# A transformer block on eight cores: modulation and weights loaded in another order, tiles in another order, x loads on another queue

## The chip, the cores and the metric

One Trainium2 chip, eight NeuronCores, all running the same program on different data. A core has a matrix engine (PE, TensorE), a vector engine (DVE), an activation engine (ACT), a general engine (POOL, GpSimd) and a sequencer that only issues transfers (SP). Each works through its own instructions in order, and semaphores make one wait for another. Transfers are issued from SP, ACT or POOL and run on 16 DMA engines of the core. The metric is the device time of the slowest core in microseconds.

## The reference

A transformer block with a batch of 4, 8192 tokens of width 1024. The six modulation vectors come from the conditioning vector `c`; the first two enter the first norm, the third scales the attention branch's result, and the rest do the same for the expert layer.

```python
mod = c @ ada_w[l] + ada_b[l]
sh1, sc1, g1, sh2, sc2, g2 = jnp.split(mod, N_MOD, axis=-1)
h = rmsnorm(x, norm1_g[l]) * (1.0 + sc1[:, None]) + sh1[:, None]
proj = h @ w_in[l]                       # 1024 x 4608
p_a, q, k, v, gate_a, gate_b = jnp.split(proj, splits, axis=-1)
y_a = spatial_gating_mixer(p_a, ...) @ w_branch_a[l]
y_b = moba_attention(rotary(q), rotary(k), v) @ w_branch_b[l]
merged = jax.nn.sigmoid(gate_a) * y_a + jax.nn.sigmoid(gate_b) * y_b
x = x + g1[:, None] * (merged @ w_out[l])
h = rmsnorm(x, norm2_g[l]) * (1.0 + sc2[:, None]) + sh2[:, None]
x = x + g2[:, None] * hierarchical_moe(h, ...)   # 32 experts, 2 per token
return rmsnorm(x, final_norm_g)
```

## The kernel before

Two cores share one batch element. Each has 4096 "own" tokens, for which it computes everything, and needs K and V of the 4096 "other" tokens too. Stages are divided by barriers, at which every engine waits for all engines and all transfers.

**Modulation** (lines from 300 on). POOL issues the loads of `ada_w` in four quarters of 1536 columns, cast from float32 to bf16 on the way, into two buffers; behind the first quarter's matmuls it issues the third quarter, `w_in` in eight pieces of 128 rows, `w_ba`, and then the last quarter. PE multiplies in twelve pieces of 512 columns (eight matmuls and one for the bias each), ACT copies to `mod`. Two DVE products make G1 and G2 from the vectors `norm1_g` and `norm2_g`. Then a barrier.

**Projection.** 64 tiles of 128 tokens, in the order other, other, own, own for each of 16 pairs. `NORM(n)` loads the x tile and the rotary table from POOL's queue, squares and sums on DVE (`RSTD`), takes the power on POOL, scales with G1 on DVE and adds SH1 on POOL to give `hb`. `HEAD(n)` does the projections: K and V for every tile; for own tiles also Q, the two gelu parts and four pieces of gates, each 512 columns, eight matmuls. Three PSUM buffers `pP` rotate. V goes out from SP right behind its projection, the second gate GB at the end of `HEAD`. `HTR(n+1)` transposes the next tile's `hb` near the end. `TAIL(n)` gives up to five pieces (K transposed and stored; query against block means; masks and gating transposes; branch product, stored as GA; queries transposed and stored as QT), which are put between the projections of `HEAD(n+1)`; an other tile has fewer places for them and does the rest at its end. The loop is `NORM(n+2)`, `TAIL(n)`, `HEAD(n+1)`, and that is the order of instructions on each engine. So on DVE the norm of tile n+2 stands ahead of the rotary of tile n+1, and SP and POOL reach an x load only behind what `HEAD(n)` gave them. Buffers of x and rotary tables are two each.

**Attention** follows with exponentials on ACT, while POOL and SP convert expert weights to bf16. **Output projection**: POOL clears `zt`, SP stores it 32 times (1 MB each) into the expert buffer `XS_d`, then a pipeline over 32 tiles runs S1 (branch product with gate, DVE), S2 (output product, GT1, x1 stored from SP), S3 (second norm with G2 and SH2) and S4 (router). POOL's addition that writes `x1` needs the store of two tiles earlier to have landed. Then dispatch, experts, and the **last stage**, which gathers, scales with GT2, norms and multiplies by `gfin`.

`fw.dma(queue, ...)` issues a transfer on the named engine; before it, that engine waits for the buffer's earlier readers and writers. `fw.op` does the same for instructions. Every instruction of one helper has the helper's line in the profile.

Of the kernel before, what the change touches and what calls it, by code (L numbers as in the profile page):

```python
# [6 lines left out]
F32 = mybir.dt.float32  # L7
# [162 lines left out]
def build(debug=False, upto=99):  # L170
# [54 lines left out]
    with ExitStack() as gs:  # L225
      try:
# [60 lines left out]
        mod = SB(gs, "mod", [128, 6144], F32); b_mod = Buf()  # L287
        gfin = SB(gs, "gfin", [128, 1024], F32); b_gfin = Buf()
# [6 lines left out]
        fw.dma("sp", gfin[:], final_g.partition_broadcast(128), writes=[b_gfin])  # L295
# [6 lines left out]
        win = SB(wst, "win", [128, 8, 4608], BF16); b_win = [Buf() for _ in range(8)]  # L302
        wba = SB(wst, "wba", [128, 4, 1024], BF16); b_wba = Buf()
        with ExitStack() as ph:
            adaw = [SB(ph, "adaw%d" % i, [128, 8, 1536], BF16) for i in range(2)]; b_adaw = [Buf(), Buf()]
            adab = SB(ph, "adab", [1, 6144], BF16); b_adab = Buf()
            c_sb = SB(ph, "c_sb", [128, 8], F32); b_csb = Buf()
            cT = SB(ph, "cT", [128, 8, 128], BF16); b_cT = Buf()
            ng = SB(ph, "ng", [128, 2048], F32); b_ng = Buf()
            pm = [PS(ph, "pm%d" % i, [128, 512], F32) for i in range(2)]; b_pm = [PBuf(), PBuf()]  # L310
            fw.dma("sp", c_sb[:], c_pk, writes=[b_csb])
            adv = ada_w.rearrange("(kc p) f -> p kc f", p=128)

            def load_ada(q):
                fw.dma("pool", adaw[q % 2][:], adv[:, :, q * 1536:(q + 1) * 1536], writes=[b_adaw[q % 2]])
            load_ada(0)
            load_ada(1)
            fw.dma("pool", adab[:], ada_b, writes=[b_adab])
            fw.dma("sp", ng[:, 0:1024], norm1_g.partition_broadcast(128), writes=[b_ng])
            fw.dma("sp", ng[:, 1024:2048], norm2_g.partition_broadcast(128), writes=[b_ng])  # L320
            for kc in range(8):
                CP("dve", cT[:, kc, :], c_sb[:, kc:kc + 1].to_broadcast([128, 128]), r=[b_csb], w=[b_cT])
            for n in range(12):
                q = n // 3
                p = pm[n % 2]; bp = b_pm[n % 2]
                c0 = (n % 3) * 512
                for kc in range(8):
                    MM(p[:, :], cT[:, kc, :], adaw[q % 2][:, kc, c0:c0 + 512], start=(kc == 0), stop=False,
                       r=[b_cT, b_adaw[q % 2]], w=[bp], sig=False)
                MM(p[:, :], ones_bf[0:1, :], adab[0:1, n * 512:(n + 1) * 512], start=False, stop=True,  # L330
                   r=[b_onesbf, b_adab], w=[bp])
                CP("act", mod[:, n * 512:(n + 1) * 512], p[:, :], r=[bp], w=[b_mod])
                if n % 3 == 2 and q + 2 < 4:
                    load_ada(q + 2)
                if n == 2:
                    for kc in range(8):
                        fw.dma("pool", win[:, kc, :], w_in[kc * 128:(kc + 1) * 128, :], writes=[b_win[kc]])
                    fw.dma("pool", wba[:], w_ba.rearrange("(kc p) f -> p kc f", p=128), writes=[b_wba])
            STT(G1, G1, 1.0, ng[:, 0:1024], ALU.add, ALU.mult, r=[b_mod, b_ng], w=[b_mod])
            STT(G2, G2, 1.0, ng[:, 1024:2048], ALU.add, ALU.mult, r=[b_mod, b_ng], w=[b_mod])  # L340
            fw.barrier()

        chk(1)
        with ExitStack() as ph:
# [12 lines left out]
            junk = SB(ph, "junk", [128, 1024], BF16); b_junk = Buf()  # L357
# [21 lines left out]
            vn1 = SB(ph, "vn1", [128, 512], F32); b_vn1 = Buf()  # L379
# [13 lines left out]
            pSV = pQ; b_pSV = b_pQ  # L393

# [15 lines left out]
            def proj(c0):  # L410
                i = pcnt[0] % NPB
                pcnt[0] += 1
                hj = hpar[0]
                for kc in range(8):
                    MM(pP[i][:, :], hT[hj][:, kc, :], win[:, kc, c0:c0 + 512], start=(kc == 0), stop=(kc == 7),
                       r=[b_hT[hj], b_win[kc]], w=[b_pP[i]], sig=(kc == 7))
                return pP[i], b_pP[i]
# [20 lines left out]
            tiles = []  # L438
            for i in range(NPAIR):
                for own in (False, True):  # L440
                    for tt in range(2):
                        tiles.append((i, own, tt))
            NT = len(tiles)

            def NORM(n):
                i, own, tt = tiles[n]
                j = n % 2
                row = (2 * i + tt) * 128
                xs_, rs_ = (x_own, rot_own) if own else (x_oth, rot_oth)
# [3 lines left out]
                STT(t32[:], xt[j][:], ss[:, 2:3], G1, ALU.mult, ALU.mult, r=[b_xt[j], b_ss, b_mod], w=[b_t32])  # L453
                TT("pool", hb[j][:], t32[:], SH1, ALU.add, r=[b_t32, b_mod], w=[b_hb[j]])

            def HEAD(n, fills=()):
# [141 lines left out]

        wst.close()
# [134 lines left out]
        with ExitStack() as ph:  # L734
# [39 lines left out]

            pc = [0]
# [32 lines left out]
            def S2b(ot):  # L808
                j = ot % 2
                for g in range(2):  # L810
                    k_ = pc[0] % 2; pc[0] += 1
                    for kc in range(8):
# [3 lines left out]
                       r=[b_pP[k_], b_mod], w=[b_t32b])  # L816
# [3 lines left out]
            def S3(ot):  # L820
                j = ot % 2
                RSTD(x1[j][:], b_x1[j], ss, b_ss, 1024)
                STT(t32c[:], x1[j][:], ss[:, 2:3], G2, ALU.mult, ALU.mult, r=[b_x1[j], b_ss, b_mod], w=[b_t32c])
                TT("pool", h2[j][:], t32c[:], SH2, ALU.add, r=[b_t32c, b_mod], w=[b_h2[j]])
# [235 lines left out]
        with ExitStack() as ph:  # L1060
# [26 lines left out]
            def Fb(ot):  # L1087
                j = ot % 2; q = ot % 4
                TT("dve", t3[j][:], t2[j][:], GT2, ALU.mult, r=[b_t2[j], b_mod], w=[b_t3[j]])
# [12 lines left out]

            load_f(0)
# [92 lines left out]
```

How the kernel before makes its waits and increments, by code:

```python
    def _wait(self, eng, deps):  # L90
        for k, (sem, val) in deps.items():
            if eng.waited.get(k, 0) < val:
                eng.h.wait_ge(sem, val)
                eng.waited[k] = val
                eng.n_instr += 1
# [22 lines left out]
    def op(self, engname, fn, reads=(), writes=(), signal=True):  # L118
        eng = self.engs[engname]
        self._wait(eng, self._deps(eng, reads, writes))
        ins = fn(eng.h)
        eng.n_instr += 1
        if signal:
            ins.then_inc(eng.sem, 1)
            eng.cnt += 1
            ev = (eng.sem, eng.cnt)
            eng.pending = False
        else:
            ev = (eng.sem, eng.cnt + 1)
            eng.pending = True
        self._update(ev, reads, writes, engname)
# [1 line left out]
    def dma(self, qname, out, in_, reads=(), writes=(), indirect=None):  # L133
        eng = self.engs[qname]
        deps = self._deps(eng, reads, writes)
        ring = self.rings[qname]
        slot = ring[self.dma_i[qname] % len(ring)]
        self.dma_i[qname] += 1
        if slot[1] > 0:
            k = id(slot[0])
            if k not in deps or deps[k][1] < slot[1]:
                deps[k] = (slot[0], slot[1])
        self._wait(eng, deps)
        if indirect is None:
            ins = eng.h.dma_start(out=out, in_=in_)
        else:
            ins = eng.h.indirect_dma_start(out=out, in_=in_, **indirect)
        eng.n_instr += 1
        slot[1] += 16
        ins.then_inc(slot[0], 16)
        self._update((slot[0], slot[1]), reads, writes)
```

## Time and profile before

| | |
|---|---|
| median of 3 runs | 4640.83 us (4636.76 to 4643.37) |
| profiled execution, span of the slowest core | 4628.0 us (cores: 4582.4 to 4628.0) |
| PE, ACT, DVE, POOL busy | 68%, 43%, 32%, 22% of the span |
| first K projection | 198.98 us |
| output projection begins | about 2620 us |
| chain that ended last | PE 34%, DMA 27%, issue 11%, DVE 9% |

The span runs from the first to the last instruction of the slowest core; the page gives no other time for that execution, and the median of the timed runs is 12.8 us above it. Shares over the whole span mix stages with different limits: the start loads weights, the projection alternates between engines, attention is led by ACT, the experts by DMA. The page's slices show this; a change in one stage is read from that stage's own timeline. In a timeline each line gives start, length, engine and line, operation, and in brackets how long the engine was idle before it and what ended that.

### The profile page before, as it was taken

To read this page: it belongs to the slowest core of one execution; us is meant where nothing else is said; L and a number is where in the kernel's file an instruction comes from. 1 tells how busy PE (TensorE), PEld (TensorE's weight loads), DVE (VectorE), ACT (ScalarE), POOL (GpSimd) and SP (SyncE) were. 2 spreads that over 40 slices of the span, in tenths; PEclk is the share of its full clock that TensorE was granted. 3 is DMA by queue.
4 is the path that set the end of the run, shared out by engine and by line. 5 is a ranking of instruction groups with operands and counts; after the bars stand their busy time and mean duration, and the time that the engine had idled before them with its cause. 6 is when DMAs were issued, how large, how long until landed. Compare 5 with 4: busy or idle time off the path is not lost.

```text
span 4628.0 us, 81729 instructions; the slowest of 8 cores (4582.4 to 4628.0 us)
## 1 busy us (share of the span) xinstructions
PE 3170.1 (68%) x26420; PEld 1976.4 (43%) x26420; DVE 1465.0 (32%) x3316; ACT 1972.5 (43%) x3602; POOL 1031.2 (22%) x1084
## 2 busy tenths in 40 slices
PE   2388788888846988888888726666308888889700
PEld 0144444444423545455455313333206666667600
DVE  0255555655521111111011113334502222222266
ACT  0044444444426989889889601111102222222232
POOL 0133333333310000010001103333251112222244
PEclk8698999999978999999899867777559999999955
DMA  8522222222247899989888683343169999993487
GB/s 144 107 83 84 89 78 87 88 77 85 87 99 146 175 218 200 189 182 197 192 191 187 180 291 125 126 138 124 41 222 318 325 318 323 325 328 128 140 282 260
DMA packets 327296, 807.35 MB, mean 174 GB/s; under 512 B 154130, under 2 KB 162978, under 8 KB 281506
## 3 DMA queue, kind: packets, MB, share of 16 engines
q0 software_dynamic: 75040, 367.17, 33.1%
q1 hardware_dynamic: 220610, 351.06, 22.9%
q10 hardware_dynamic: 31232, 83.90, 5.8%
q8 instruction: 223, 3.65, 0.3%
q14 instruction: 191, 1.56, 0.1%
HBM read 663.71 MB, written 316.67 MB: 212 GB/s over the span
## 4 chain that ended last, share of the span: by engine, by line
PE 34%; DMA 27%; issue 11%; DVE 9%; POOL 6%; ACT 6%; SPq 3%; another core or an unknown queue 2%; ACTq 1%; DVEq 0%; POOLq 0%
DMA vsb<-V_d 8%; PE pP L237 7%; DMA xs<-XS_d 7%; PE pG L237 6%; PE pS L237 5%; PE pO L237 5%; PE pPc L237 4%; PE pY L237 4%; SPq L145 3%; DMA WB_d<-cv 2%; DMA yhi<-Y_d,idx_all 2%; DMA xt<-x_oth 2%; ACT pTt L243 2%; DVE kr L252 2%
## 5 line engine op out<-in xcount | busy, mean ns | idle before, releaser
L243 ACT ACTIVATE pTt<-pS 128x512 bf16<-128x512 f32 (+1 forms) x2176 | 1082.1, 691 | 114.8 <-PE pS L237 107.6
L237 PE MATMUL pS<-qta,kta 96*128 96x256 bf16 (+1 forms) x4352 | 847.1, 280 | 87.0 <-DMA qta<-QT_d 77.3
L237 PE MATMUL pO<-vsb,pTt 128*128 128x65 bf16 x8576 | 650.7, 196 | 165.3 <-POOL pTt L252 147.5
L237 PE MATMUL pP<-win,hT 128*128 128x512 bf16 x2816 | 682.6, 396 | 46.0 <-ACT hT L247 24.1
L237 PEld LDWEIGHTS pO<-vsb,pTt 128*128 128x128 bf16 x8576 | 470.6, 99 | 567.6 <-issue 511.7
L237 PEld LDWEIGHTS pP<-win,hT 128*128 128x128 bf16 x2816 | 277.5, 103 | 373.7 <-issue 112.7
L237 PEld LDWEIGHTS pS<-qta,kta 96*128 96x128 bf16 x4352 | 287.9, 100 | 90.3 <-issue 88.3
L252 DVE TENSOR_TENSOR pTt<-pTt,tri_bf 128x128 bf16<-128x128 bf16 x128 | 28.7, 224 | 896.7 <-ACT pTt L243 896.6
L237 PE MATMUL pY<-wd,hidT 128*128 128x512 bf16 x1024 | 268.1, 405 | 35.8 <-ACT xT L247 20.7
L252 POOL TENSOR_TENSOR pTt<-pTt,tri_bf 128x128 bf16<-128x128 bf16 x128 | 53.7, 420 | 998.3 <-DVE pTt L252 998.2
L237 PE MATMUL pG<-xT,wg 128*128 128x256 bf16 x2048 | 267.0, 274 | 3.3 <-DMA wg<-WB_d,widx 3.3
L237 PE MATMUL pG<-xT,wu 128*128 128x256 bf16 x2048 | 266.2, 273 | 1.5 <-DMA wu<-WB_d,widx 1.5
L247 ACT CAST h2b<-h 128x1024 bf16<-128x1024 f32 x32 | 33.5, 1045 | 531.9 <-POOL h L252 531.9
L243 ACT ACTIVATE sg<-pG 128x256 f32<-128x256 f32 x256 | 98.4, 384 | 373.6 <-PE pG L237 325.7
L240 PE MATMUL pH<-ident_f,h 128*128 128x128 f32 x256 | 62.1, 424 | 268.1 <-POOL h L252 268.1
L240 PE MATMUL pX<-ident_bf,xs 128*128 128x128 bf16 x1024 | 81.8, 239 | 228.5 <-DMA xs<-XS_d 228.4
L237 PEld LDWEIGHTS pG<-xT,wg 128*128 128x128 bf16 x2048 | 225.3, 113 | 18.4 <-issue 3.5
L237 PEld LDWEIGHTS pG<-xT,wu 128*128 128x128 bf16 x2048 | 224.8, 113 | 2.4 <-issue 1.9
L252 DVE TENSOR_TENSOR hidT<-sg,pG 128x256 bf16<-128x256 f32 x256 | 107.8, 421 | 352.7 <-ACT sg L243 341.6
L252 POOL TENSOR_TENSOR x<-t32b,xtc 128x1024 f32<-128x1024 f32 x32 | 94.7, 2958 | 423.7 <-DVE t32b L252 341.5
L240 PEld LDWEIGHTS pX<-ident_bf,xs 128*128 128x128 bf16 x1024 | 76.1, 150 | 235.8 <-issue 235.8
L252 POOL TENSOR_TENSOR hb<-t,mod 128x1024 bf16<-128x1024 f32 x64 | 150.0, 2344 | 107.9 <-DVE rtmp L252 104.7
(203 smaller groups left out, 4187.8 us busy)
## 6 DMA issues: line engine op xcount, KB each, us to landing
WB_d<-cv SPq DMA_DIRECT2D x96, 1024.0 KB
Y_d<-ysb SPq DMA_DIRECT2D x128, 512.0 KB
cv<-w_gate POOLq DMA_DIRECT2D x32, 1024.0 KB
cv<-w_up POOLq DMA_DIRECT2D x32, 1024.0 KB
cv<-w_down POOLq DMA_DIRECT2D x32, 1024.0 KB
XS_d<-zt SPq DMA_DIRECT2D x32, 1024.0 KB
xs<-XS_d ACTq DMA_DIRECT2D x64, 512.0 KB
xt<-x_oth POOLq DMA_DIRECT2D x32, 512.0 KB
```

Source lines behind the costliest of these rows:

```text
L145: ins = eng.h.dma_start(out=out, in_=in_)
L237: fw.op("pe", lambda e: e.matmul(o, lhsT=lhsT, rhs=rhs, start=start, stop=stop), r, w, sig)
L240: fw.op("pe", lambda e: e.transpose(out=o, in_=i, identity=ident), r, w, sig)
L243: fw.op("act", lambda e: e.activation(out=o, in_=i, func=func, **kw), r, w)
L247: fw.op("act", lambda e: e.copy(out=o, in_=i), r, w)
L252: fw.op(eng, lambda e: e.tensor_tensor(out=o, in0=a, in1=b, op=op), r, w)
```

## The change

The phase that computed the whole modulation and its barrier go. `ada_w` is cut into twelve pieces of 512 columns. The first four (SH1 and the factor of G1) are loaded first, into the place of two column groups of `w_in` and into two buffers `adx`; then the column groups of `w_in` for K, V and Q, and behind the four modulation steps the rest of `w_in` (now loaded by groups of 512 columns instead of 128 rows), `w_ba` and two more pieces. The other eight modulation steps run before tiles 12, 14, ... 26, with the loads of later pieces behind them. The six vectors have a buffer record each. The tiles come in another order: six other tiles, then two own and two other in turn, and six own at the end. x tiles and rotary tables are loaded from SP instead of POOL, the first two ahead of everything. The product for G2 moves to the output projection, with its load behind the zero stores; `gfin` is loaded in the last stage. `vn1` shares the buffer of `vg`, and an unused buffer goes.

```diff
@@ constants
-        mod = SB(gs, "mod", [128, 6144], F32); b_mod = Buf()
-        gfin = SB(gs, "gfin", [128, 1024], F32); b_gfin = Buf()
+        mod = SB(gs, "mod", [128, 6144], F32); b_modc = [Buf() for _ in range(6)]
...
-        fw.dma("sp", gfin[:], final_g.partition_broadcast(128), writes=[b_gfin])
@@ the phase of its own that computed the modulation goes; in its place buffers and functions
-        win = SB(wst, "win", [128, 8, 4608], BF16); b_win = [Buf() for _ in range(8)]
+        win = SB(wst, "win", [128, 8, 4608], BF16); b_win = [Buf() for _ in range(9)]
...
-            for n in range(12):
...
-                CP("act", mod[:, n * 512:(n + 1) * 512], p[:, :], r=[bp], w=[b_mod])
...
-            STT(G1, G1, 1.0, ng[:, 0:1024], ALU.add, ALU.mult, r=[b_mod, b_ng], w=[b_mod])
-            STT(G2, G2, 1.0, ng[:, 1024:2048], ALU.add, ALU.mult, r=[b_mod, b_ng], w=[b_mod])
-            fw.barrier()
+        ada_home = [(win[:, :, 3584:4096], b_win[7]), (win[:, :, 4096:4608], b_win[8]),
+                    (adx[0][:], b_adx[0]), (adx[1][:], b_adx[1])]
...
+        def load_ada(n):
+            t_, b_ = ada_buf(n)
+            fw.dma("pool", t_, adv[:, :, n * 512:(n + 1) * 512], writes=[b_])
+            fw.dma("pool", bias_home(n)[0][0:1, :], ada_b[:, n * 512:(n + 1) * 512], writes=[bias_home(n)[1]])
+
+        def load_win(g):
+            fw.dma("pool", win[:, :, g * 512:(g + 1) * 512], w_iv[:, :, g * 512:(g + 1) * 512], writes=[b_win[g]])
+
+        def ada_mm(n, p, bp):
+            t_, b_ = ada_buf(n)
             for kc in range(8):
...
+                MM(p[:, :], cT[:, kc, :], t_[:, kc, :], start=(kc == 0), stop=False, r=[b_cT, b_], w=[bp], sig=False)
+            MM(p[:, :], ones_bf[0:1, :], bias_home(n)[0][0:1, :], start=False, stop=True, r=[b_onesbf, bias_home(n)[1]], w=[bp])
+            CP("act", mod[:, n * 512:(n + 1) * 512], p[:, :], r=[bp], w=[b_modc[n // 2]])
@@ projection stage
-            vn1 = SB(ph, "vn1", [128, 512], F32); b_vn1 = Buf()
+            vn1, b_vn1 = vg, b_vg
...
+            load_ada(0)
+            load_ada(1)
+            load_ada(2)
+            load_ada(3)
+            load_win(3)
+            load_win(4)
+            load_win(2)
...
-            tiles = []
+            LEAD = 3
+            tiles = [(i, False, tt) for i in range(LEAD) for tt in range(2)]
             for i in range(NPAIR):
-                for own in (False, True):
-                    for tt in range(2):
-                        tiles.append((i, own, tt))
+                tiles += [(i, True, tt) for tt in range(2)]
+                if i + LEAD < NPAIR:
+                    tiles += [(i + LEAD, False, tt) for tt in range(2)]
...
-            def NORM(n):
-                i, own, tt = tiles[n]
+            def NORM(n, load=True):
                 j = n % 2
-                row = (2 * i + tt) * 128
-                xs_, rs_ = (x_own, rot_own) if own else (x_oth, rot_oth)
-                fw.dma("pool", xt[j][:], xs_[row:row + 128, :], writes=[b_xt[j]])
-                fw.dma("pool", rot[j][:], rs_[row:row + 128, :], writes=[b_rot[j]])
+                if load:
+                    XLOAD(n)
...
+            def XLOAD(n):
...
+                fw.dma("sp", xt[j][:], xs_[row:row + 128, :], writes=[b_xt[j]])
+                fw.dma("sp", rot[j][:], rs_[row:row + 128, :], writes=[b_rot[j]])
...
-            NORM(0)
-            NORM(1)
+            fw.dma("sp", GAt[:], norm1_g.partition_broadcast(128), writes=[b_GAt])
+            XLOAD(0)
+            XLOAD(1)
+            for q in range(4):
+                ada_step(q)
+            STT(G1, G1, 1.0, GAt[:], ALU.add, ALU.mult, r=[b_modc[1], b_GAt], w=[b_modc[1]])
+            for g in (0, 1, 5, 6, 7, 8):
+                load_win(g)
+            fw.dma("pool", wba[:], w_ba.rearrange("(kc p) f -> p kc f", p=128), writes=[b_wba])
+            load_ada(4)
+            load_ada(5)
+            NORM(0, False)
+            NORM(1, False)
             HEAD(0)
             for n in range(NT):
+                if 12 <= n < 28 and n % 2 == 0:
+                    q = 4 + (n - 12) // 2
+                    ada_step(q)
+                    if q + 2 < 12:
+                        load_ada(q + 2)
                 if n + 2 < NT:
                     NORM(n + 2)
@@ output projection, behind the loop of 32 zero stores
+            fw.dma("sp", t32a[:], norm2_g.partition_broadcast(128), writes=[b_t32a])
+            STT(G2, G2, 1.0, t32a[:], ALU.add, ALU.mult, r=[b_modc[4], b_t32a], w=[b_modc[4]])
@@ last stage, ahead of its first load
+            gfin = SB(ph, "gfin", [128, 1024], F32); b_gfin = Buf()
+            fw.dma("sp", gfin[:], final_g.partition_broadcast(128), writes=[b_gfin])
```

## Rows read from the trace of the kernel before

**Rows 1.** Timeline of the start, PE, DVE and POOL: start, length, instruction, idle before it.
```profile
33.90 3.57 PE L237 MATMUL pm<-adaw,cT 128*128 128x512 bf16 x8 [33.90 <-DMA adaw<-ada_w]
...
52.53 0.58 PE L237 MATMUL pm<-adab,ones_bf 1*128 1x512 bf16 x1 [15.06 <-DMA adab<-ada_b]
...
61.72 4.28 POOL L145 DMA_DIRECT2D win<-w_in  x8
...
190.08 1.23 DVE L264 SCALAR_TENSOR_TENSOR junk_g<-xt 128x1024 bf16<-128x1024 f32 x1 [4.02 <-DMA xt<-x_oth]
...
198.98 5.29 PE L237 MATMUL pP<-win,hT 128*128 128x512 bf16 x16 [1.25 <-ACT hT L247]
```

**Rows 2.** Busy time by stretch: PE, PEld, DVE, ACT, POOL, clock, DMA share, GB/s.
```profile
300.00:1300.00 1000.00, 825.21 (x4621) 435.63 (x4620) 568.34 (x1469) 416.07 (x622) 308.82 (x339) 0.92 0.27 84
```

**Rows 3.** Waits, projection stage: waiter, releaser, us in total, times, longest.
```profile
DVE junk_g L264 <- DMA xt<-x_oth: 109.7, 31, 6.6
...
DVE junk_g L264 <- DMA xt<-x_own: 78.5, 16, 5.3
```

**Rows 4.** Timeline of a cycle of four tiles, DVE, PE and ACT.
```profile
457.12 1.22 DVE L264 SCALAR_TENSOR_TENSOR junk_g<-xt 128x1024 bf16<-128x1024 f32 x1 [3.53 <-DMA xt<-x_oth]
...
482.06 1.23 DVE L264 SCALAR_TENSOR_TENSOR junk_g<-xt 128x1024 bf16<-128x1024 f32 x1 [3.30 <-DMA xt<-x_oth]
...
496.67 1.22 DVE L264 SCALAR_TENSOR_TENSOR junk_g<-xt 128x1024 bf16<-128x1024 f32 x1
...
500.70 2.58 DVE L252 TENSOR_TENSOR kr<-rtmp 128x64 f32<-128x64 f32 x2
...
504.97 1.89 PE L237 MATMUL pP<-win,hT 128*128 128x512 bf16 x8 [1.36 <-ACT hT L247]
...
508.12 1.23 DVE L264 SCALAR_TENSOR_TENSOR junk_g<-xt 128x1024 bf16<-128x1024 f32 x1 [4.84 <-DMA xt<-x_own]
...
516.29 0.63 ACT L243 ACTIVATE QA<-qr 128x512 bf16<-128x512 f32 x1 [4.22 <-DVE qr L252]
...
527.71 1.23 DVE L264 SCALAR_TENSOR_TENSOR junk_g<-xt 128x1024 bf16<-128x1024 f32 x1 [3.50 <-DMA xt<-x_oth]
```

**Rows 5.** Timeline and one stretch of the output projection, SP, DVE, POOL.
```profile
2621.57 109.14 SPq L145 DMA_DIRECT2D XS_d<-zt  x32
...
2626.59 0.69 DVE L252 TENSOR_TENSOR t32a<-pPc,gbt 128x512 f32<-128x512 f32 x1 [6.04 <-PE pPc L237]
...
2670.69 0.69 DVE L252 TENSOR_TENSOR t32b<-pPc,mod 128x512 f32<-128x512 f32 x1 [0.76 <-PE pPc L237]
...
2730.86 2.91 SPq L145 DMA_DIRECT2D X_d<-x  x2
...
2743.31 2.34 POOL L252 TENSOR_TENSOR x<-t32b,xtc 128x1024 f32<-128x1024 f32 x1 [82.30 <-DMA X_d<-x]
...
2621.00:2744.00 123.00, 33.12 (x158) 16.52 (x158) 18.97 (x26) 6.62 (x9) 9.50 (x6) 0.61 1.03 343
```

**Rows 6.** Timeline of POOL in the cycle of rows 4.
```profile
452.73 0.60 POOL L145 DMA_DIRECT2D xt<-x_oth  x1
...
477.90 0.60 POOL L145 DMA_DIRECT2D xt<-x_oth  x1
...
489.45 0.58 POOL L145 DMA_DIRECT2D xt<-x_own  x1
...
504.08 0.58 POOL L145 DMA_DIRECT2D xt<-x_own  x1
```

**Rows 7.** Timeline of SP's own queue in the cycle of rows 4.
```profile
455.02 0.32 SPq L145 DMA_DIRECT2D GB_d<-sgb  x1
...
481.84 0.32 SPq L145 DMA_DIRECT2D GB_d<-sgb  x1
...
497.70 0.32 SPq L145 DMA_DIRECT2D QT_d<-qtas  x1
...
501.93 0.32 SPq L145 DMA_DIRECT2D V_d<-vb  x1
```

More of the change, by code:

```diff
@@ new lines, in build @@
+        mst = ExitStack()
+        adab = [SB(mst, "adab%d" % i, [1, 512], BF16) for i in range(2)]; b_adab = [Buf(), Buf()]
+        adx = [SB(mst, "adx%d" % i, [128, 8, 512], BF16) for i in range(2)]; b_adx = [Buf(), Buf()]
+        c_sb = SB(mst, "c_sb", [128, 8], F32); b_csb = Buf()
+        cT = SB(mst, "cT", [128, 8, 128], BF16); b_cT = Buf()
+        fw.dma("sp", c_sb[:], c_pk, writes=[b_csb])
+        adv = ada_w.rearrange("(kc p) f -> p kc f", p=128)
+        w_iv = w_in.rearrange("(kc p) f -> p kc f", p=128)
@@ L356, in build @@
             rot, b_rot = D2("rot", [128, 128], F32)
-            junk = SB(ph, "junk", [128, 1024], BF16); b_junk = Buf()
             ss = SB(ph, "ss", [128, 8], F32); b_ss = Buf()
@@ L393, in build, with bias_home @@
             pSV = pQ; b_pSV = b_pQ
+            def bias_home(n):
+                return (krb[n % 2], b_krb[n % 2]) if n in (2, 3) else (adab[n % 2], b_adab[n % 2])
+            load_ada(0)
[5 more added lines that the diff above has]
+            load_win(2)
+            for kc in range(8):
+                CP("dve", cT[:, kc, :], c_sb[:, kc:kc + 1].to_broadcast([128, 128]), r=[b_csb], w=[b_cT])
             fw.dma("sp", wsp_f[:], w_sp.rearrange("g t s -> t g s"), writes=[b_wspf])
@@ L583, in TAIL, with ada_step @@
                 return [p1, p2, p3, p4, p5] if own else [p1]
-            NORM(0)
-            NORM(1)
+            def XLOAD(n):
+                i, own, tt = tiles[n]
+                j = n % 2
+                row = (2 * i + tt) * 128
+                xs_, rs_ = (x_own, rot_own) if own else (x_oth, rot_oth)
+                fw.dma("sp", xt[j][:], xs_[row:row + 128, :], writes=[b_xt[j]])
+                fw.dma("sp", rot[j][:], rs_[row:row + 128, :], writes=[b_rot[j]])
+            def ada_step(n):
+                k = pcnt[0] % NPB
+                pcnt[0] += 1
+                ada_mm(n, pP[k], b_pP[k])
+            fw.dma("sp", GAt[:], norm1_g.partition_broadcast(128), writes=[b_GAt])
[11 more added lines that the diff above has]
+            NORM(1, False)
             HEAD(0)
             for n in range(NT):
+                if 12 <= n < 28 and n % 2 == 0:
[3 more added lines that the diff above has]
+                        load_ada(q + 2)
                 if n + 2 < NT:
@@ L597, in build @@
             fw.barrier()
+        mst.close()
         wst.close()
@@ L822, in S3 @@
                 RSTD(x1[j][:], b_x1[j], ss, b_ss, 1024)
-                STT(t32c[:], x1[j][:], ss[:, 2:3], G2, ALU.mult, ALU.mult, r=[b_x1[j], b_ss, b_mod], w=[b_t32c])
-                TT("pool", h2[j][:], t32c[:], SH2, ALU.add, r=[b_t32c, b_mod], w=[b_h2[j]])
+                STT(t32c[:], x1[j][:], ss[:, 2:3], G2, ALU.mult, ALU.mult, r=[b_x1[j], b_ss, b_modc[4]], w=[b_t32c])
+                TT("pool", h2[j][:], t32c[:], SH2, ALU.add, r=[b_t32c, b_modc[3]], w=[b_h2[j]])
                 CP("act", h2b[:], h2[j][:], r=[b_h2[j]], w=[b_h2b])
```

45 lines of the change are left out of this document (8 added, 37 removed).

## Prediction

> **What bounds the kernel now.** I read the page's forty slices first, to see in which slices PE, DVE or DMA runs full, then the stretch of the span that each edit touches, and there the timelines of single engines: what an instruction waited for stands at its end. The edits touch three places: the start, the projection stage from the first K projection on, and the first tiles of the output projection after 2620 us.
>
> The start is bound by weight loading. The first quarter of the modulation weights is in use at 33.90 us and the second, with the bias, at 52.53, so 3.1 MB of bf16, read as 6.3 MB of float32, came in 18.6 us, 338 GB/s. POOL had issued all of the input weights by 66, in front of the last quarter of the modulation weights. The first norm begins only at 190.08 and the first K projection at 198.98 [rows 1].
>
> In the projection stage no engine is full: PE is busy for 825 of 1000 us and DMA for 0.27 [rows 2]. The DVE waits 188 us for x tiles [rows 3], and this wait sets the pace. The norm of tile n+2 stands in the DVE's order ahead of the rotary of tile n+1, so a late x tile holds up the rotary, then the gating and masks, then the PE. A cycle of two own and two other tiles takes 70.6 us (457.12 to 527.71 in [rows 4]).
>
> After 2620 SP zeroes the expert buffer with 32 stores; it issues the last near 2730.7, and the store of the first x1 tile, right behind, holds POOL until 2743.31 [rows 5].
>
> **The change part by part.** Durations are of the profiled execution, span 4628.0 us; the sum is then laid on the median, 4640.8, which is 12.8 more.
>
> *Start.* Four 512-column pieces (SH1 and G1, 8.4 MB read) come first, SP loads some 2.8 MB beside them. Before, 7.9 MB (6.3 and SP's 1.6) were in at 33.90; at 338 GB/s that is 23.4 us of transfer and 10.5 of start-up. Now 11.2 MB make 33.1 + 10.5 = 43.6; rows of the pieces are a third as long, which no row prices (nothing to 6 us), I add 2. After the last piece come its nine matmuls (3.6 us for eight as at 33.90 [rows 1], one more for the bias), copy and the G1 product, together 6; then norm to first K projection as before, 198.98 - 190.08 = 8.9. First K projection at about 61: a gain of **138** (125 to 146). The K and V columns land 6 and 12 us after the modulation pieces, in time. The removed barrier is inside this term.
>
> *Order of tiles.* Six "other" tiles lead, needing K and V weights alone; the rest of the weights (16.8 MB read, 50 us, with the tiles' own traffic some 64) are in at about 122, when six tiles at about 10 us have passed: just hidden, at most 10 us late. Later the cycle own, own, other, other is as before. By the kind of the neighbour (distances in [rows 4]: own after own 24.9, other after own 14.6, other after other 11.5, own after other 19.6) two steps of each of the first and third kind replace two of each of the others: +4. The six lead tiles load x against full DMA: +5. Together **+9** (0 to 20).
>
> *x loads from POOL's queue to SP's.* This is the largest cost. SP waits in order, so what stands before the x load decides. Take one cycle:
> - A, behind the first own tile: POOL issued the load at 452.73, behind the gating's layer norm [rows 6]. SP has the store of the tile's second gate in front, which goes out at 455.02 [rows 7], so the load starts at 455.34.
> - A', behind the second own tile: 477.90 [rows 6] against 481.84 + 0.32 = 482.16 [rows 7].
> - B, behind the first other tile: 489.45 [rows 6] against 498.02, behind the query store at 497.70 [rows 7].
> - C, behind the second other tile: 504.08 [rows 6] against 502.25, behind V's store [rows 7]: earlier.
>
> From issue to the waiting norm POOL's loads took 4.39, 4.16 and 4.04 (first, second, last of [rows 6] against [rows 4]). No SP load of this size with a waiting reader is in the trace. Below, it is bounded by the bytes alone, 524 kB at 338 GB/s, 1.6 us; above, by 4.2 plus 1.6 for the 524 kB gate store that stands in front in the same queue, 5.8. I take 4.6, nearest to POOL's rows, with a quarter of the store. Then the norm starts at 459.9 in A (+2.8), 486.8 in A' (+4.7) and 502.6 in B (+5.9), against 457.12, 482.06 and 496.67 [rows 4]. A and A' go through whole, since the DVE runs with hardly a gap from that norm to the last mask and the PE's gating transposes wait for it. In B the chain norm to rotary takes 500.70 + 2.58 - 496.67 = 6.6, so C's norm can start at 509.2 instead of 508.12; its load, landed by 506.9, no longer holds it (4.84 us of wait gone). What is late next is the K projection of the following own tile, 504.97 + 5.9 = 510.9; K, V and Q at 1.89 us each and 0.7 of small matmuls between end near 517.3, and with 1.3 of rotary the scaled queries start near 518.7 instead of 516.29 [rows 4]: +2.4 left of B and C. A cycle costs 2.8 + 4.7 + 2.4 = 9.9. Thirteen cycles make 129, and the six own tiles at the end, which have one step A and three A', 17: **+146** (27 with 1.6 us a load, 197 with 5.8).
>
> The Trainium skill, "DMA: Bandwidth & Descriptors", section "Latency and other measured facts", gives a first byte after 0.6 us for a transfer issued from SP and 1 us from GpSimd. No row here compares the two; by it an x load would be 0.4 us shorter, 1.2 us a cycle, and the sum below would be +38 instead of +55.
>
> Against the change speaks the same page's section "Queues, rings and completion order": descriptors of one queue are consumed in order. The x1 store behind the zero stores agrees, with 12.4 us from issue to landing [rows 5]; by this rule alone each load takes the full 5.8, and the sum would be +106, which is the forecast's own upper end.
>
> *Eight modulation steps amid the projections.* Each is nine matmuls (2.3 us at full clock) before the K projection of a tile that follows; the PE there waits for the DVE in A and for the norm in B, which hides them. Without that cover they cost 8 x 2.3 = 18. Six loads of 2.1 MB read fall beside x loads, 1 to 1.5 us each: **+8** (0 to 25).
>
> *G2 in the output projection.* The load of norm2's weights is issued on SP behind the 32 zero stores, and the product with it heads the DVE's order of the stage. Before, the DVE began at 2626.59 and had the third tile's product ready at 2670.69 + 0.69, 44.8 us of work under cover of the zeroing; POOL took it up at 2743.31, when the first x1 store had landed [rows 5]. Now the norm2 load stands where that store stood. Fourteen loads of 0.5 MB shared the zeroing, about five will: 4.7 MB less, 14 us sooner at the 343 GB/s of that stretch [rows 5], so it lands near 2730. Then 1.3 us of product and 40 to 45 of tiles: third tile at 2771 to 2776. **+30** (20 to 46).
>
> *Rest.* The final norm's weights load at the head of the last stage, whose first use is three tiles later; the layer norm's shared buffer is free 20 us before its next writer; aliases and fewer buffers run nothing. No cost; without the cover, 1.6 us for the load.
>
> Sum: -138 + 9 + 146 + 8 + 30 = **+55**, 4640.8 + 55 = about **4696**.
>
> **The rivals.**
> - *The x loads come in time.* An SP load of 1.6 us leaves A' alone late, 27 instead of 146: -138 + 9 + 27 + 8 + 30 = -64, **4577**, faster. For it: POOL issues slowly (0.60 us [rows 6] against 0.32 for a store on SP [rows 7]), and DMA is idle for three quarters of the stage [rows 2]. Against it: the three measured loads all take over 4 us at that low load. It decides below some 7 us a cycle, loads of about 3.5 us. Chance 0.27.
> - *The zero stores don't hold norm2's load.* Then the 30 fall away: **4666**. Against: the x1 store in the same place was held. Chance 0.12.
> - *POOL stops at its loads.* Nine loads stand in POOL's order before the first norm's power. If its queue accepts only part, the norm waits until most weights are in, near 100 instead of 52: some +45, **4741**. Against: POOL issued eight loads of 1.2 MB in 4.28 us [rows 1] while earlier ones were in flight; but those were fewer, longer rows. Chance 0.10.
>
> **How the numbers follow.** The forecast, with both costs as sized, has 0.51. A difference under 0.2% (9 us) can't be told from none. Faster comes from the first rival less its edge, 0.22, and small loads in the second and the forecast, 0.03: 0.25. Within 0.2%: 0.10, the edges between the first rival and the others. Slower 0.65. The range: the ends of the load term give 4577 and 4747; with the other terms' bounds 4590 to 4765 leaves out about 2 in 10, most of it below. The forecast's own range is 4665 to 4745.
>
> **What would show it.** First K projection at 55 to 72. In the steady stage, x loads issued just behind the gate and query stores, DVE waits for x of some 280 us or more instead of 188, cycles of 78 to 84 us. DVE idle from 2620 (shifted) to the landing of norm2's weights, its first product some 100 us later than before in the stage. Wrong if cycles stay near 71 us, if the wait for x shrinks, or if the first K projection comes after 80.

## The result, and the profile after

The changed kernel takes **4800.1 us** (median; 4776.3 to 4830.8) beside 4638.8 for the kernel before, on the same chip: a ratio of 1.037, 95% interval 1.031 to 1.044. The forecast had the direction, 4696 and a range that ends at 4765: the loss is 161 us and not 55.

In some executions the cores of one die show a lower granted clock and take longer: the times of the experiments are medians of the others, beside those of the kernel before on the same chip, and the rows of after are those of core 0, whose die stood at 0.83 beside 0.77 on the other. Where a step is compared in size, it is the mean over eight cores, up to the end of attention those of the kernel norm2_first below, which is the same up to there and whose cores all stand at 0.82 to 0.83.

| step | forecast | measured | read from |
|---|---|---|---|
| start, to the first V store | -138 | -130 | 199.7 us before, 69.9 after |
| first to last V store | +163 | +259 | 1103.3 before, 1362.1 after |
| attention | 0 | -7 | last V store to first zero store: 1301.9, 1294.7 |
| second norm, to the first scatter | +30 | +25 to +34 | first zero store to first scatter: 730.8, 756.0 (die of core 0), 764.8 (eight cores) |
| from there to the end | 0 | +6 | 1267.7, 1274.1 (norm2_first) |
| sum | +55 | +153 to +162 | medians: +161 |

The whole miss lies between the first and the last V store. Of the 259, thirteen cycles of two own and two other tiles make 16.5 each (70.7 before, 87.2 after, from the stores of the second gate, two apart): 215. The six own tiles at the end add 22 (two pairs take 126 us here, 104 with the loads on POOL, see x_pool_from_8). The last 22 are left for the lead tiles.

The start, PE, DVE and POOL of core 0, against [rows 1]: start, length, instruction, idle before it.

```profile
24.62 3.57 PE L237 MATMUL pP<-win,cT 128*128 128x512 bf16 x8 [17.02 <-DMA win<-ada_w]
...
44.62 3.57 PE L237 MATMUL pP<-adx,cT 128*128 128x512 bf16 x8 [2.52 <-DMA adx<-ada_w]
...
60.58 5.05 PE L237 MATMUL pP<-win,hT 128*128 128x512 bf16 x16 [1.35 <-ACT hT L247]
```
```profile
50.78 1.22 DVE L264 SCALAR_TENSOR_TENSOR junk_g<-xt 128x1024 bf16<-128x1024 f32 x1
```
```profile
9.08 6.21 POOL L145 DMA_DIRECT2D win<-w_in  x7
```

The last of four modulation pieces is in use at 44.62 (43.6 was worked out, 45.6 with the 2 us that were added) and the first K projection begins at 60.58 (61). POOL has issued seven column groups by 15.3 without a wait.

The stretch of [rows 2] and the waits of [rows 3], core 0 (columns as there; waits from 200 to 1450 us):

```profile
300.00:1300.00 1000.00, 732.08 (x3888) 389.20 (x3887) 450.65 (x1211) 346.62 (x521) 221.48 (x199) 0.83 0.27 76
```
```profile
DVE junk_g L264 <- DMA xt<-x_oth: 175.9, 24, 8.9
...
DVE junk_g L264 <- DMA xt<-x_own: 119.8, 20, 8.2
```

DMA is as idle as before, the DVE waits 296 us for x where 188 were read before and 280 forecast, and PE's granted clock is 0.83 where it was 0.92. All engines do less in the same 1000 us.

A cycle of core 0, on SP, DVE, PE and ACT, against [rows 4, 7]:

```profile
677.69 0.32 SPq L145 DMA_DIRECT2D GB_d<-sgb  x1
678.16 0.33 SPq L145 DMA_DIRECT2D xt<-x_oth  x1
...
707.57 0.32 SPq L145 DMA_DIRECT2D GB_d<-sgb  x1
708.36 0.33 SPq L145 DMA_DIRECT2D xt<-x_oth  x1
...
730.08 0.32 SPq L145 DMA_DIRECT2D QT_d<-qtas  x1
730.55 0.54 SPq L145 DMA_DIRECT2D xt<-x_own  x1
...
762.92 0.32 SPq L145 DMA_DIRECT2D GB_d<-sgb  x1
```
```profile
682.52 1.23 DVE L264 SCALAR_TENSOR_TENSOR junk_g<-xt 128x1024 bf16<-128x1024 f32 x1 [6.65 <-DMA xt<-x_oth]
...
712.78 1.22 DVE L264 SCALAR_TENSOR_TENSOR junk_g<-xt 128x1024 bf16<-128x1024 f32 x1 [8.19 <-DMA xt<-x_oth]
...
734.80 1.23 DVE L264 SCALAR_TENSOR_TENSOR junk_g<-xt 128x1024 bf16<-128x1024 f32 x1 [6.00 <-DMA xt<-x_own]
...
741.31 1.22 DVE L264 SCALAR_TENSOR_TENSOR junk_g<-xt 128x1024 bf16<-128x1024 f32 x1
```
```profile
719.83 1.94 PE L237 MATMUL pM<-kmbd,qT 128*128 128x64 f32 x8 [6.88 <-DVE kmbd L261]
...
741.13 1.01 PE L240 MATMUL pT<-ident_bf,hb 128*128 128x128 bf16 x8 [7.57 <-POOL hb L252]
...
743.49 3.20 PE L237 MATMUL pP<-win,hT 128*128 128x512 bf16 x8 [1.36 <-ACT hT L247]
```
```profile
753.55 0.63 ACT L243 ACTIVATE QA<-qr 128x512 bf16<-128x512 f32 x1 [1.64 <-DVE qr L252]
```

Each x load is issued right behind the store that was named, at 678.16, 708.36 and 730.55, and its norm begins 4.36, 4.42 and 4.25 us later. The cycle takes 85.2 us (677.69 to 762.92) against 70.6. In front of the transposes behind the third norm PE now waits 7.57 us, and the K projection behind them takes 3.20 instead of 1.89 [rows 4]; the masks' product waits 6.88 and takes 1.94. The same two places in the cycle before:

```profile
489.14 1.08 PE L237 MATMUL pM<-kmbd,qT 128*128 128x64 f32 x8 [1.96 <-DVE kmbd L261]
...
503.01 0.61 PE L240 MATMUL pT<-ident_bf,hb 128*128 128x128 bf16 x8 [2.05 <-POOL hb L252]
```

### The profile page after: what moved, and what is told of

The parts are those of the page before. It is cut to its first block, busy times and chain, and to the rows that moved or that the text cites. A ratio compares the mean times of both kernels' runs of the same rounds, so it can differ in the third digit from the quotient of the medians.

```text
span 4807.7 us, 81514 instructions; the slowest of 8 cores (4716.7 to 4807.7 us)
## 1 busy us (share of the span) xinstructions
PE 3307.2 (69%) x26224; PEld 2093.3 (44%) x26420; DVE 1441.2 (30%) x3316; ACT 1976.0 (41%) x3602; POOL 987.4 (21%) x976
## 4 chain that ended last, share of the span: by engine, by line
PE 41%; DMA 26%; issue 10%; DVE 8%; POOL 5%; ACT 5%; SPq 3%; ACTq 1%; DVEq 0%; POOLq 0%
PE pP L237 13%; DMA xs<-XS_d 9%; PE pS L237 7%; DMA vsb<-V_d 5%; PE pO L237 5%; PE pG L237 5%; PE pPc L237 4%; PE pY L237 3%; DMA xt<-x_oth 3%; SPq L145 2%; DMA yhi<-Y_d,idx_all 2%; ACT pTt L243 2%; DMA xt<-x_own 2%; DVE kr L252 2%; POOL h L252 2%
## 5 line engine op out<-in xcount | busy, mean ns | idle before, releaser
L237 PE MATMUL pS<-qta,kta 96*128 96x256 bf16 (+1 forms) x4352 | 923.7, 304 | 86.1 <-DMA qta<-QT_d 75.4
L237 PE MATMUL pP<-win,hT 128*128 128x512 bf16 x2731 | 786.4, 447 | 37.5 <-POOL ss L252 15.7
L237 PE MATMUL pO<-vsb,pTt 128*128 128x65 bf16 x8576 | 678.3, 203 | 141.7 <-POOL pTt L252 119.1
L237 PEld LDWEIGHTS pO<-vsb,pTt 128*128 128x128 bf16 x8576 | 503.9, 103 | 514.1 <-issue 448.5
L237 PEld LDWEIGHTS pP<-win,hT 128*128 128x128 bf16 x2816 | 305.7, 112 | 426.1 <-issue 359.4
L237 PEld LDWEIGHTS pS<-qta,kta 96*128 96x128 bf16 x4352 | 303.2, 104 | 89.8 <-issue 88.1
L237 PE MATMUL pY<-wd,hidT 128*128 128x512 bf16 x960 | 249.6, 399 | 43.2 <-ACT xT L247 28.8
L264 DVE SCALAR_TENSOR_TENSOR junk_g<-xt 128x1024 bf16<-128x1024 f32 x64 | 78.3, 1224 | 401.2 <-DMA xt<-x_oth 262.1
```

The costliest lines, as they stand in the source:

```text
L237: fw.op("pe", lambda e: e.matmul(o, lhsT=lhsT, rhs=rhs, start=start, stop=stop), r, w, sig)
L264: fw.op("dve", lambda e: e.scalar_tensor_tensor(out=junk_g[:], in0=src, scalar=1.0, in1=src, op0=ALU.mult, op1=ALU.mult, accum_out=ss_[:, ...
```

## Experiments

Cycles named "late" are the seventh to the thirteenth, behind the modulation steps; each is the mean over those seven and eight cores. The late cycle before takes 70.7 us and after 87.3.

**before_x_on_sp: the move alone, in the kernel before**

```diff
-                fw.dma("pool", xt[j][:], xs_[row:row + 128, :], writes=[b_xt[j]])
-                fw.dma("pool", rot[j][:], rs_[row:row + 128, :], writes=[b_rot[j]])
+                fw.dma("sp", xt[j][:], xs_[row:row + 128, :], writes=[b_xt[j]])
+                fw.dma("sp", rot[j][:], rs_[row:row + 128, :], writes=[b_rot[j]])
```


> The kernel before with only the x tile and rotary loads moved from POOL's queue to SP's, same place in the program. Theory: the move alone makes the long cycle, 85-89 us instead of 70.6, so 16 * 15-18 = +240 to +290, about 4880 to 4930, clock in the stage 0.83 or less. Rival (9.9 us a cycle as predicted, the rest from other edits): 4639 + 158 = about 4797.

4866.8 us beside 4641.2, 226 slower: below the theory's range, but farther from the rival's 4797; the late cycle is 87.8. From the first to the last V store this kernel takes 254 us more than the kernel before, and attention 11 less. From 754.26 to 1368.62 seven cycles pass on core 0 (stores of the second gate, fourteen apart; SP's timeline):

```profile
754.26 0.32 SPq L145 DMA_DIRECT2D GB_d<-sgb  x1
...
1368.62 0.32 SPq L145 DMA_DIRECT2D GB_d<-sgb  x1
```

Neither the new order of tiles nor the modulation steps are needed for the loss: 17 us a cycle come with the move alone.

**x_early_on_sp: on SP still, but ahead of the stores**

```diff
 def NORM(n): ...
-                    XLOAD(n)
+                    XLOAD(n, x=False)         # the rotary table alone
 def HEAD(n): ...
+                if n + 2 < NT:
+                    XLOAD(n + 2, r=False)     # the x part alone
                 P, bP = proj(1536)
```


> The changed kernel, but the x tile of n+2 is issued on SP at the head of the projections of tile n, ahead of that tile's stores; the rotary table stays where it was. Theory (place in SP's order is the cost, and the slow PE clock behind the long waits multiplies it): DVE waits for x nearly vanish behind the six lead tiles, the cycle falls from 86 to 65-70 us, granted clock in 300-1300 us back to 0.9, time 4800 - 13*18 - 17 = about 4550 (4470 to 4600). Rival (place costs only the 9.9 us a cycle of the prediction, the rest comes from the tile order and the modulation steps): 4800 - 146 = about 4654, cycles near 76.

4461.4 us beside 4641.2, faster than the kernel before and just below the theory's range. The late cycle is 64.8, the granted clock from 560 to 1040 us 0.95 on core 0 (0.83 in the changed kernel), and the DVE's waits for x between 540 and 1110 us shrink on core 0 to one row (138.6 us in the changed kernel):

```profile
DVE junk_g L264 <- DMA xt<-x_own: 4.5, 6, 1.6
```

The same place in a cycle of core 0, from B's norm to the scaled queries (one record of the K projection is missing in the row):

```profile
642.05 1.22 DVE L264 SCALAR_TENSOR_TENSOR junk_g<-xt 128x1024 bf16<-128x1024 f32 x1
...
649.14 1.44 DVE L264 SCALAR_TENSOR_TENSOR junk_g<-xt 128x1024 bf16<-128x1024 f32 x1 [0.51 <-DMA xt<-x_own]
```
```profile
650.97 3.19 PE L237 MATMUL pP<-win,hT 128*128 128x512 bf16 x7 [1.74 <-DVE ss L258]
```
```profile
662.96 0.63 ACT L243 ACTIVATE QA<-qr 128x512 bf16<-128x512 f32 x1 [1.28 <-DVE qr L252]
```

So the loads are not late because they run from SP; the place in its order is what costs. With the loads early, the waits that the kernel before had go too, 5.9 us a cycle. From B's norm to the queries it is still 20.9 us here, though nothing there waits long for x.

**x_pool_from_8: all loads back on POOL**

```diff
-                fw.dma("sp", xt[j][:], ...)        # rot likewise
+                q_ = "sp" if n < 8 else "pool"
+                fw.dma(q_, xt[j][:], ...)
...
-                    if q + 2 < 12: load_ada(q + 2)
                 if n + 2 < NT: NORM(n + 2)
+                if 12 <= n < 28 and n % 2 == 0 and q + 2 < 12: load_ada(q + 2)
```


> The changed kernel with x and rotary loads of tiles 8 and later back on POOL, the later modulation loads issued behind them. Theory: cycle back at 70-72 us, projection stage ends some 90 us before that of the kernel before, time 4800 - 13*16 - 17 = about 4575 (4540 to 4610), that is faster than before. Rival (order of tiles and modulation steps cost part of the long cycle): cycles of 76 or more, about 4650.

4570.5 us, ratio to before 0.986 (0.979 to 0.994). The late cycle is 70.8, as before: the order of tiles costs nothing in it (its +4 was forecast for the ends of the stage), and 87.3 - 70.8 = 16.5 is the price of the move to SP, where 9.9 was forecast. The three cycles that hold modulation loads in front of an x load on POOL take 78 to 81 us on core 0; in the changed kernel those cycles are no longer than the rest, so that the eight steps cost nothing there.

**own_x_on_pool and other_x_on_pool: steps B and C, and A and A', priced apart.** The edit of x_pool_from_8 with another choice of tiles:

```diff
-                q_ = "sp" if n < 8 else "pool"
+                q_ = "pool" if n >= 8 and own else "sp"        # own_x_on_pool
+                q_ = "pool" if n >= 8 and not own else "sp"    # other_x_on_pool
```


> The changed kernel, the x and rotary loads of own tiles alone back on POOL from the ninth tile on (prediction's steps B and C undone, A and A' kept). In the late cycles of core 0 (85.5 us in the changed kernel, 71.7 with all of these loads on POOL) it prices B and C alone. The prediction's own account (B and C leave 2.4 us of a cycle) gives 83 to 84 us. Theory now (C gives back less of B than forecast, since ACT's copy in front of the query rotary and K projections of 2.7 to 3.2 us were left out: some 5 us) gives 80 to 81.5 us; time some 4730 to 4770 us.

> The changed kernel, the x and rotary loads of the other half's tiles alone back on POOL from the ninth tile on (A and A' undone, B and C kept). Late cycles of core 0: the prediction's own account (A 2.8 and A' 4.7) gives 78 us. Theory now (A and A' as forecast plus about a third more, since PE and DVE run on short of cover behind the longer wait) gives 75.5 to 77 us; time some 4660 to 4710 us. If the two kernels together save clearly less than the 14 us of all loads on POOL, the waits cover one another and no step has a price of its own.

4687.8 us (ratio 1.019, 1.013 to 1.024) and 4640.9 (1.007, 1.004 to 1.010), beside 4600.6. Core 2 of each, fourteen stores of the second gate apart:

```profile
668.24 0.32 SPq L145 DMA_DIRECT2D GB_d<-sgb  x1
...
1232.70 0.32 SPq L145 DMA_DIRECT2D GB_d<-sgb  x1
```
```profile
628.57 0.32 SPq L145 DMA_DIRECT2D GB_d<-sgb  x1
...
1170.42 0.32 SPq L145 DMA_DIRECT2D GB_d<-sgb  x1
```

These are 80.6 and 77.4 us a cycle; over eight cores 81.3 and 77.4. Without B and C a cycle is 6.0 shorter (2.4 forecast), without A and A' 9.9 (7.5 forecast). Together that is 15.9 of the 16.5, so the prices add and no wait hides another. The expectations spoke of core 0, and there the cycles are 83.7 and 76.5: the first is what the prediction's own account gives, the second what the theory gives. But cores 0 and 1 of own_x_on_pool have a granted clock of 0.74 and 0.75 from 560 to 1040 us; the other six, at 0.87 to 0.89, take 80.7, which prices B and C at 6.6 and the two pairs at all of the 16.5. The times are below what was expected of them (by 42 and 19 us): own_x_on_pool also frees the six own tiles at the end (110 us from the last cycle to the last V store, beside 132 in the changed kernel and in other_x_on_pool), and the chip was quicker (its kernel before took 4601).

**x_early_own_only: the early load in own tiles alone**

```diff
-                    XLOAD(n)
+                    XLOAD(n, x=not tiles[n - 2][1])
 def HEAD(n): ...
+                if own and n + 2 < NT:
+                    XLOAD(n + 2, r=False)
```


> The changed kernel, the x load of tile n+2 issued at the head of tile n only where tile n is an own tile; where it is one of the other half's, the load stays behind tile n's V store. It splits the 20.6 us by which the cycle of four tiles of core 0 was shortened (86.0 to 65.4). Theory (each x load that stands behind a store of the tile shows its whole latency of 4.3 to 4.7 us, and two of the four still do): cycle 73 to 76 us, DVE's waits for x about half of those in the changed kernel, time 4610 to 4680 us. Rival (only the place behind the last gate store counts, since V's store comes early enough in an other tile): cycle 65 to 68 us, time 4510 to 4550 us.

4562.8 us, ratio 0.989 (0.981 to 0.998); late cycle 71.9, between the two forecasts. The two loads that still stand behind an other tile's stores cost 71.9 - 64.8 = 7.1, beside the 6.0 to 6.6 above. Neither expectation was met in the time: the theory had put a whole latency on both, but only the first of them shows on core 0 (6.66 us at 652.06, none at 658.57).

**pe_kept_busy: is it the clock?** Unused products, whose results nothing reads, fill PE behind V's projection of the other tiles.

```diff
+            def WARM(m):
+                k_ = pcnt[0] % NPB
+                for z in range(m):
+                    MM(pP[k_][:, :], hT[hpar[0]][:, z % 8, :], win[:, z % 8, 0:512], ..., sig=(z == m - 1))
...
                 fw.dma("sp", V_d[kti * 128:(kti + 1) * 128, :], vb[:], reads=[b_vb])
+                if n >= 6 and not own and tt == 0:
+                    WARM(24)
                 fill()
                 if not own:
+                    if n >= 6 and tt == 1:
+                        WARM(24)
                     if n + 1 < NT:
                         HTR(n + 1)
```


> The changed kernel with 24 extra matmuls (results not used) behind V's projection of each other tile from tile 6 on, in the PE's long waits for the masks and for the next norm. Theory: part of the longer cycle is PE at half clock behind the long waits; with it filled the K projection of the first own tile takes 1.9 instead of 3.6 us, the cycle shortens by 4-7 us, time about 4710 to 4750, granted clock in 300-1300 us 0.9 or more. Rival (the clock is a symptom, the path is the loads and the DVE): 4800 or a little more, since the extra matmuls only fill idle time or get in the way.

4780.5 us, ratio to before 1.032 (1.024 to 1.040). The stage's granted clock rises to 0.92 on core 0 from 0.83, and the masks' product at the place shown above is back at its length before, with its wait:

```profile
711.20 1.08 PE L237 MATMUL pM<-kmbd,qT 128*128 128x64 f32 x8 [1.72 <-DVE kmbd L261]
```

The late cycle on the die of core 0 goes from 87.3 to 85.2, 2 us where 4 to 7 were expected, and the time lies nearer the rival's. The K projection of the first own tile doesn't get shorter: its mean over the late cycles is 3.8 us here and 3.8 in norm2_first, where 1.9 was expected. So with the filling the clock gives back about 2 of the 16.5 us. The filling itself stands in front of some transposes, so the clock's whole share may be more; that wasn't tried.

**weights_after_lead: why the lead tiles take 14 us each**

```diff
-            for g in (0, 1, 5, 6, 7, 8): load_win(g)     # w_ba, load_ada(4), load_ada(5) likewise
...
             for n in range(NT):
+                if n == 3:
+                    for g in (0, 1, 5, 6, 7, 8): load_win(g)
```


> The changed kernel, the loads of the six remaining groups of w_in, of w_ba and of two pieces of ada_w moved from ahead of the first tile to behind the third: it tells what made the six lead tiles take 14 us each where 10 were forecast. Theory (the x loads share a DMA that those weights keep full, and take 9 to 11 us instead of 4.5): the V stores of the first four tiles lie about 10 us apart on core 0 instead of 9 to 20, the x loads of tiles 2 to 4 land 4 to 5 us behind their issue; the first own tile then waits for weights that come later, so the end is the same or later. Rival (the spacing is SP's and DVE's order, not the transfers): the first V stores stay 12 to 15 us apart on average and the x loads' time is as now.

4829.5 us in one run; only the lead tiles are compared. First the x loads of tiles 2 and 4 on SP and their norms on DVE in the changed kernel, core 0, then the same in this one:

```profile
66.89 0.43 SPq L145 DMA_DIRECT2D xt<-x_oth  x1
...
96.06 0.58 SPq L145 DMA_DIRECT2D xt<-x_oth  x1
```
```profile
77.07 1.22 DVE L264 SCALAR_TENSOR_TENSOR junk_g<-xt 128x1024 bf16<-128x1024 f32 x1 [11.24 <-DMA xt<-x_oth]
...
105.22 1.23 DVE L264 SCALAR_TENSOR_TENSOR junk_g<-xt 128x1024 bf16<-128x1024 f32 x1 [12.70 <-DMA xt<-x_oth]
```
```profile
73.00 0.33 SPq L145 DMA_DIRECT2D xt<-x_oth  x1
...
95.87 0.39 SPq L145 DMA_DIRECT2D xt<-x_oth  x1
```
```profile
77.25 1.23 DVE L264 SCALAR_TENSOR_TENSOR junk_g<-xt 128x1024 bf16<-128x1024 f32 x1 [5.88 <-DMA xt<-x_oth]
...
99.62 1.22 DVE L264 SCALAR_TENSOR_TENSOR junk_g<-xt 128x1024 bf16<-128x1024 f32 x1 [7.95 <-DMA xt<-x_oth]
```

From issue to norm an x load takes 10.2 and 9.2 us beside the weights and 4.3 and 3.8 without them. Four lead tiles then take 10.9 us each (V stores from 72.50 to 116.24) instead of 13.8 (66.39 to 121.53). The Trainium skill, "DMA: Bandwidth & Descriptors", "Queues, rings and completion order", says that a DMA engine takes turns between the queues that have work, a packet at a time; a load that takes 2.4 times as long beside another queue's stream agrees with it. The weights come later for the own tiles instead: the second of them stores its second gate at 203.30, against 192.63 in the changed kernel.

**norm2_first: the second norm's vector ahead of the zero stores**

```diff
+            fw.dma("sp", t32a[:], norm2_g.partition_broadcast(128), writes=[b_t32a])
             for s_ in range(NSLOT // 2):
                 fw.dma("sp", XS_d[...], zt[:], reads=[b_zt])
-            fw.dma("sp", t32a[:], norm2_g.partition_broadcast(128), writes=[b_t32a])
```


> The changed kernel with one line moved: the load of the second norm's vector is issued ahead of the 32 zero stores instead of behind them. Theory (the vector's place behind those stores on SP holds the second norm by about 35 us): the G2 product on DVE ends within 30 us of the first zero store instead of 108 us, the third tile's x arrives on POOL about 122 us after it instead of 156, and the time falls by the 17 to 35 us by which the first scatter now comes later than before the change: 4765 to 4783 us beside 4800. Rival (the 108 us lie beside the zero stores themselves, on which the scatter waits anyway): the product is early, the first scatter isn't, and the time stays within 8 us of 4800.

4762.8 us, ratio to before 1.028 (1.021 to 1.035). Zero stores and the vector's load on SP, its product on DVE and the third tile's x on POOL, core 0, first in the changed kernel, then here, against [rows 5]:

```profile
2696.75 90.32 SPq L145 DMA_DIRECT2D XS_d<-zt  x32
2787.17 2.98 SPq L145 DMA_DIRECT2D t32a<-norm_g  x1
```
```profile
2802.41 1.23 DVE L261 SCALAR_TENSOR_TENSOR mod<-mod,t32a 128x1024 f32<-128x1024 f32 x1 [106.68 <-DMA t32a<-norm_g]
```
```profile
2849.81 3.00 POOL L252 TENSOR_TENSOR x<-t32b,xtc 128x1024 f32<-128x1024 f32 x1 [12.50 <-DVE t32b L252]
```
```profile
2714.22 0.33 SPq L145 DMA_DIRECT2D t32a<-norm_g  x1
2717.27 112.50 SPq L145 DMA_DIRECT2D XS_d<-zt  x32
```
```profile
2718.16 1.23 DVE L261 SCALAR_TENSOR_TENSOR mod<-mod,t32a 128x1024 f32<-128x1024 f32 x1 [1.90 <-DMA t32a<-norm_g]
```
```profile
2843.59 2.34 POOL L252 TENSOR_TENSOR x<-t32b,xtc 128x1024 f32<-128x1024 f32 x1 [87.42 <-DMA X_d<-x]
```

The product moves from 105.7 us behind the first zero store to 0.9, the third tile's x from 153.1 to 126.3 (121.7 before), and the first scatter from 756.0 (die of core 0) to 730.4, where the kernel before had it. The forecast's mechanism is shown; its price is 25 us by these two. Over eight cores the stretch takes 756 to 772 us in the eight kernels here that have the vector behind the stores and 728 to 731 in the four others, so the price varies, from 25 to 43; why wasn't looked into.

**early_x_and_norm2: both corrections.** The edits of x_early_on_sp and norm2_first together.

> Both corrections: the x load of tile n+2 issued on SP ahead of tile n's first store (as in x_early_on_sp, 4505.8 us) and the second norm's vector ahead of the zero stores. Theory (the two costs lie in different stages and add): 4471 to 4489 us. Rival (the second norm's wait is hidden once the first stage is short, or by the zero stores): 4500 to 4510 us.

**4421.3 us**, ratio to before 0.956 (0.950 to 0.962): faster than both kernels. The two costs add. The time is 50 below the theory's lower end, which had counted from 4505.8, the median of all four runs of x_early_on_sp; from the 4461.4 above it lies 40 lower. The cores' spans are 41 us shorter in the mean than those of x_early_on_sp (4387.7, 4428.8), and the second norm's stretch alone is 43 shorter (771.4 there, 728.3 here); the stages ahead of it agree within 2 us.

## Why the prediction was wrong

**Right.** The start: -130 beside -138, the last modulation piece within 1.1 us and the first K projection within 0.5 of their forecast on core 0. That closeness is in part luck: core 0 is the earliest of eight (60.6 to 67.1, mean 64.2), and the 198.98 before were read from one of the latest (187.0 to 199.1, mean 193.0). POOL did not stop at its loads (its first power, at 52.48, waits for the DVE), so that rival falls. The second norm's load behind the zero stores: +25 to +34 beside +30; the rival without it falls too. The direction and the cause, x loads that SP's order holds back, are shown by before_x_on_sp and x_early_on_sp; the first rival (loads in time, faster) falls with the 4.25 to 4.42 us from issue to norm.

**Wrong: the size of the x load term**, +146 forecast and 215 + 22 = 237 measured. Its latency wasn't the fault. Behind the store in front, the norms began after 4.83 us (A, 4.88 forecast), 5.21 (A', 4.96) and 4.72 (B, 4.90), and C's 6.51 behind B's (6.6). From issue to norm SP's loads took 4.25 to 4.42 us and POOL's 4.04 to 4.39 [rows 6]. (The Trainium skill, "DMA: Bandwidth & Descriptors", "Latency and other measured facts", lists a first byte after 0.6 us for SP's path and 1 us for GpSimd's; no run here shows that. The order within a queue, which the Trainium skill states in the same page's "Queues, rings and completion order", was priced at 5.8 for a load behind a gate store; the 4.36 and 4.42 speak against that price, though the sum it gave lay nearer.) The DVE's idle time in front of the four norms grew by 9.6 us a late cycle, from 11.8 to 21.4, nearly the 9.9 that the forecast put on the cycle; the cycle grew by 16.6. What was mis-sized is what follows a late norm. From norm to norm, late cycles and eight cores, A to A' grew by 5.9 us (24.4 to 30.3; 4.7 forecast), A' to B by 7.3 (15.2 to 22.5; 5.9 forecast), and B to the next A by 3.2 (31.3 to 34.5), where 0.7 less was forecast:

- *"+2.4 left of B and C"* is the step that failed: own_x_on_pool gives 6.0 to 6.6, which is about B's whole lateness (5.9 forecast). The forecast let C give 3.5 of it back, by putting C's queries 16.1 us behind B's norm. They start 19.8 behind it, and 19.9 before the change, though the DVE's wait for C's x, 5.0 us before, is gone: nothing is given back. What the DVE no longer waits for, PE needs. From the start of the K projection to the end of Q it takes 9.0 us, where 6.4 had been counted; K starts 0.5 later than counted, and Q's rotary and copy take 0.5 more. The 6.4 came from one cycle with a K of 1.89, which is that of 18 of the 56 late cycles before; there the mean of K is 2.8 and from K to Q it is 8.1. In the cycle shown here K takes 3.20, and the queries start at 753.55, 18.75 behind B's norm. A long wait in front of K isn't needed for that: in x_early_on_sp, where the DVE hardly waits for x and the clock is 0.95, K to Q takes 9.0 as well and the queries start 19.5 behind B's norm (means as above). Why K is slow at this place in most cycles stays open.
- *"A and A' go through whole"*: they go through with interest, 9.9 instead of 7.5 (other_x_on_pool). From A' norm to the query store pass 17.3 us (712.78 to 730.08), 15.6 before [rows 4, 7]: the masks' product takes 1.94 us behind a wait of 6.88, and in pe_kept_busy 1.08.
- The cycle shown loses 14.6 and the mean 16.6, since some cycles lose more behind B. The one that begins at 1018.64 on core 0 takes 89.5, with a wait of 8.97 us for the transposes and a K projection of 3.57.

Thus a wait that would go was priced as time won, and a wait that came as a shift with all work behind it as long as before. Neither held. PE's clock has a part in it: at a granted clock of 0.83 the stage's cycles are about 2 us longer than in pe_kept_busy at 0.92, of the 6.6 that the forecast missed a cycle, and cores 0 and 1 of own_x_on_pool (0.74 and 0.75) take 2.4 more than the other six. That the clock is all of the interest on A and A' isn't shown.

**Two misses that nearly cancel.** The lead tiles took 84 us (66.39 to 150.33) where 60 and 5 for shared DMA were forecast; the weights still to come were also counted at 16.8 MB, and nine loads of 2.1 MB are 18.9. The order of tiles and the eight modulation steps, 4 and 8, cost nothing that the cycles show. That the two nearly cancel is luck.

**Open.** Attention is 7 us shorter (11 in before_x_on_sp) and the last part 6 longer; neither was looked into.

## What to carry to other kernels

Before a load is moved to an engine that issues in order, look up which store stands in front of it there, and when that store's data are ready; if the load's buffer is free earlier, issue it ahead of that store (here 334 us lay between two places in one queue, 1362.1 and 1028.5 from the first to the last V store). A wait that goes is not time won until the next path to the same place has been followed to its end, over several cycles and not one: here PE's path was as long as the one through the DVE's wait. And a wait on a path that runs through several engines can cost more than its own length: price it by a run that has it, not as a shift. Put small loads that gate a stage ahead of bulk stores.

## What the runs showed of the hardware that was not expected

A load of 524 kB on SP, right behind a store of as much in the same queue, reached its reader about as soon as the loads on POOL did (4.36 and 4.42 us beside 4.04 to 4.39). POOL issued eleven loads of 2.1 MB each and four biases between 3.4 and 15.3 us without being held, while SP needed 90 and 112 us to issue 32 stores of 1 MB. An x load beside a DMA that is kept full by another queue took 2.4 times its time (10.2 and 9.2 beside 4.3 and 3.8 us).
